# Blocks of x cut to the tokens in use, and yielding weight transfers of 96 and 32 rows, in a decoder layer on eight cores

### What is the reference?

```python
u = rmsnorm(h, g_mix)
z = u @ w_in                       # 2048 x 7184: HGRN2 q, f, i, g; GLA q, k, v, r; gate code
...                                # gated linear recurrences over the whole history, per head
h = h + y @ w_out                  # 2048 x 2048
m = rmsnorm(h, g_mlp) @ w_up       # 2048 x 8192
h = h + square(relu(m)) @ w_down   # 8192 x 2048
gate = sigmoid(rmsnorm(h, g_ple) @ w_pg)
h = h + gate * (p @ w_pp)
return rmsnorm(h, g_final)
```

### What does the change do?

The x blocks of a core hold only the columns from its first token on (512, 384, 256 or 128 a row tile), packed, and the engines read them so. The yielding transfers have 96 and then 32 rows; the window grows from 63 to 75 blocks on cores 1 and 5 and from 12 to 15 on cores 3 and 7. The loads of the first blocks move into the branch of each kind, behind the first piece of the first weight block. Each kind now has a branch of its own for the loads.

```diff
-YIELD_RUN, YIELD_ROWS = 4, 64
-YIELD = {2: (H_UP + 5 * KT, H_DOWN + 5 * DOWN_CHUNKS - 2), 3: (H_UP + 2 * KT, H_UP + 2 * KT + 24)}
+YIELD_RUN, YIELD_ROWS = 4, 96
+YIELD = {2: (H_UP + 5 * KT, H_DOWN + 6 * DOWN_CHUNKS + 6), 3: (H_UP + 2 * KT, H_UP + 2 * KT + 30)}
...
+            def x_rows(n, a, width):
+
+                flat = io["xT"][n].rearrange("q d -> (q d)")[0:P * 4 * width]
+                return flat.rearrange("(a q d) -> a q d", a=a, q=P)
+
+            def w_first(k):
+
+                src = pieces(items[1][1](rooms[slot_of[1]])[1], 4)
+                sp.dma_start(rooms[slot_of[1]][:, k * S:(k + 1) * S], src[k]).then_inc(w_first_landed[k], 16)
...
                 dst = rooms[slot]
+                width = S - STARTS[kind]
                 if first == "x":
-                    src = io["xT"][what]
+                    dst, src = dst[:, 0:4 * width], x_rows(what, 1, width)[0]
...
-                            w = slice(k * S, (k + 1) * S)
-                            sp.dma_start(x_dst[:, w], x_src[k]).then_inc(x_first_landed[k], 16)
-                            sp.dma_start(w_dst[:, w], w_src[k]).then_inc(w_first_landed[k], 16)
+                            sp.dma_start(x_dst[:, k * width:(k + 1) * width], x_src[k]).then_inc(x_first_landed[k], 16)
+                            if k:
+                                w_first(k)
...
             def loads(kind):
 
+                for n in range(n_code):
+                    load(kind, n)
                 n = n_code
...
-            for n in range(n_code):
-                load(n)
+            w_first(0)
             core = sp.partition_id()
             with sp.If(core % 2 < 1):
-                loads(0)
+                with sp.If(core % 4 < 2):
+                    loads(0)
+                with sp.Else():
+                    loads(1)
...
+                def x_room(n):
+
+                    return rooms[slot_of[x_item[n]]][:, 0:4 * (S - t0)].rearrange("q (k t) -> q k t", k=4)
...
-                    act.activation(u[:, k, 0, toks], rooms[slot_of[x_item[k // 4]]][:, k % 4 * S + t0:(k % 4 + 1) * S],
+                    act.activation(u[:, k, 0, toks], x_room(k // 4)[:, k % 4, :],
                                    ACT.Identity, scale=col(C_MIX + k)).then_inc(u_hi_ready, 1)
...
-                    x = rooms[slot_of[x_item[k // 4]]][:, k % 4 * S + t0:(k % 4 + 1) * S]
+                    x = x_room(k // 4)[:, k % 4, :]
```

More of the change, by code:

```diff
@@ L558, in wait_room, with load @@
                         sp.wait_ge(hk_dve[ROOM_T.index(slot)], 24)
-            def load(n, rows=None):
+            def x_rows(n, a, width):
[4 more added lines that the diff above has]
+                sp.dma_start(rooms[slot_of[1]][:, k * S:(k + 1) * S], src[k]).then_inc(w_first_landed[k], 16)
+            def load(kind, n, rows=None):
                 if rows is None or rows.start == 0:
@@ L572, in load @@
                 if n == 2:
-                    x_dst, x_src = rooms[slot_of[0]], pieces(io["xT"][0], 4)
-                    w_dst, w_src = rooms[slot_of[1]], pieces(items[1][1](rooms[slot_of[1]])[1], 4)
+                    x_dst, x_src = rooms[slot_of[0]], x_rows(0, 4, width)
                     own_src = pieces(src, 2)
@@ L603, in loads @@
                         for m in run:
-                            load(m, rows)
+                            load(kind, m, rows)
                     if not run:
-                        load(n)
+                        load(kind, n)
                     n += max(len(run), 1)
-            for n in range(n_code):
-                load(n)
+            w_first(0)
             core = sp.partition_id()
             with sp.If(core % 2 < 1):
-                loads(0)
+                with sp.If(core % 4 < 2):
+                    loads(0)
+                with sp.Else():
+                    loads(1)
             with sp.Else():
@@ L740, in x_square @@
                     dst = x_sq if n else x_acc
-                    act.activation(by_k(dst), by_k(rooms[slot_of[x_item[n]]]), ACT.Square).then_inc(x_squared, 1)
+                    act.activation(by_k(dst), x_room(n), ACT.Square).then_inc(x_squared, 1)
                 def ln_exp(dst, src, step, count, done, n):
@@ L2333 @@
         padded[:, :, S - upto:] = xT[:, :, :upto]
-        blocks = np.ascontiguousarray(padded.reshape(P, CHUNKS_OF, D).transpose(1, 0, 2))
-        blocks[0] = in_pieces(blocks[0], 4)
+        t0 = STARTS[2 * (core % 2) + core // 2 % 2]
+        blocks = np.zeros((CHUNKS_OF, P * D), np.float32)
+        for n in range(CHUNKS_OF):
+            used = padded[:, 4 * n:4 * n + 4, t0:]
+            used = used.transpose(1, 0, 2) if n == 0 else used
+            blocks[n, :used.size] = used.reshape(-1)
+        blocks = blocks.reshape(CHUNKS_OF, P, D)
         in_maps.append({"in_xT": blocks, "in_xT_own": np.ascontiguousarray(xT[:, :, upto - OWN:upto]),
```

### What did one profiled run look like?

How to read it: one execution, slowest core, us unless ns; L and a number is a source line. 1 busy time by engine, 2 the same in 40 slices (tenths; PEclk the granted TensorE clock), 3 DMA queues, 4 the chain that set the end, 5 groups by cost and what they waited for, 6 DMA issues and landing times.

```text
span 865.7 us, 12283 instructions; the slowest of 8 cores (840.3 to 865.7 us)
## 1 busy us (share of the span) xinstructions
PE 828.5 (96%) x3718; PEld 626.7 (72%) x3718; DVE 664.2 (77%) x792; ACT 546.1 (63%) x721; POOL 59.0 (7%) x59
## 2 busy tenths in 40 slices
PE   7999999999999999999999999999999999998894
PEld 5887878788888888888865666676768666764453
DVE  4766879997676764467759998989888898886772
ACT  5833776644645663357539777777777677776581
POOL 0000214410000031100000000000000000000022
PEclk9999999999999999999999999999999999999998
DMA  8964444344353544449999899999999999999991
GB/s 254 330 226 145 158 140 153 135 146 146 128 164 105 156 144 162 142 145 329 392 390 413 305 409 399 394 424 418 386 419 368 426 423 345 330 341 342 332 330 33
DMA packets 34495, 236.54 MB, mean 273 GB/s; under 512 B 3824, under 2 KB 4080, under 8 KB 6512
## 3 DMA queue, kind: packets, MB, share of 16 engines
q1 hardware_dynamic: 34272, 235.07, 74.1%
q10 hardware_dynamic: 144, 0.52, 0.2%
HBM read 235.06 MB, written 0.52 MB: 272 GB/s over the span
## 4 chain that ended last, share of the span: by engine, by line
PE 68%; DVE 10%; issue 7%; ACT 6%; SPq 4%; DMA 4%; POOL 0%; ACTq 0%; DVEq 0%; POOLq 0%
PE ps L1854 6%; PE ps L1856 6%; PE ps L1855 6%; PE ps L2054 5%; PE ps L2093 5%; PE ps L2055 5%; DVE lo L1163 5%; PE ps L2094 4%; PE ps L2052 4%; SPq L591 4%; DMA raw<-in_w_pg 4%; PE ps L2090 4%; PE ps L1849 3%; ACT w_hi L715 3%; PE ps L1851 3%
## 5 line engine op out<-in xcount | busy, mean ns | idle before, releaser
L1163 DVE TENSOR_TENSOR lo<-raw,w_hi 128x1024 fp32r<-128x1024 f32 x376 | 450.9, 1239 | 106.5 <-ACT w_hi L715 105.5
L715 ACT ACTIVATE w_hi<-raw 128x1024 fp32r<-128x1024 f32 x378 | 381.5, 1051 | 113.5 <-PE ps L1856 33.5
L1854 PE MATMUL ps<-u,w_hi 128*128 128x512 f32 x320 | 126.9, 397 | 2.8 <-DVE lo L1163 2.8
L1856 PE MATMUL ps<-u,lo 128*128 128x512 f32 x320 | 124.9, 390 | 0.0
L1855 PE MATMUL ps<-u,w_hi 128*128 128x512 f32 x320 | 124.7, 390 | 0.0
L2093 PE MATMUL ps<-w_hi,a_stat 128*128 128x512 f32 x216 | 94.5, 438 | 6.7 <-DVE lo L1163 6.6
L2054 PE MATMUL ps<-w_hi,x_stat 128*128 128x512 f32 x212 | 92.7, 437 | 2.2 <-DVE lo L1163 2.0
L2094 PE MATMUL ps<-lo,a_stat 128*128 128x512 f32 x216 | 84.8, 392 | 0.0
L2055 PE MATMUL ps<-lo,x_stat 128*128 128x512 f32 x212 | 83.2, 392 | 0.0
L1854 PEld LDWEIGHTS ps<-u,w_hi 128*128 128x128 f32 x320 | 60.1, 188 | 17.1 <-issue 5.2
L1856 PEld LDWEIGHTS ps<-u,lo 128*128 128x128 f32 x320 | 60.1, 188 | 12.8
(11 more groups left out here) (234 smaller groups left out, 1089.6 us busy)
## 6 DMA issues: line engine op xcount, KB each, us to landing
raw<-in_w_up SPq DMA_DIRECT2D x64, 1024.0 KB, 9.4
raw<-in_w_down SPq DMA_DIRECT2D x64, 1024.0 KB, 10.1
raw<-in_w_in SPq DMA_DIRECT2D x54, 1024.0 KB, 5.8
raw<-in_w_out SPq DMA_DIRECT2D x16, 1024.0 KB, 9.2
raw<-in_w_pg SPq DMA_DIRECT2D x15, 1024.0 KB, 33.8
raw<-in_xT SPq DMA_DIRECT2D x3, 1024.0 KB, 16.2
raw<-in_xT SPq DMA_DIRECT2D x4, 256.0 KB, 7.1
raw<-in_w_in SPq DMA_DIRECT2D x4, 256.0 KB, 7.6
```

The costliest lines, as they stand in the source:

```text
L715: act.activation(stage(kind, hf), raw_half(hf), ACT.Copy).then_inc(w_hi_ready, 1)
L1163: v.tensor_tensor(lo_half(hf), raw, hi.bitcast(F32), ALU.subtract).then_inc(w_lo_ready, 1)
L1854: pe.matmul(out[:, toks], hi[:, w], u[:, k, 0, toks], start=first, stop=False)
L1856: mm = pe.matmul(out[:, toks], lo[:, w], u[:, k, 0, toks], start=False, stop=last)
```

### What were the times without the change?

| What | Value |
| --- | --- |
| Median of 3 runs (870.07, 868.97, 915.49) | 870.07 us |
| The profiled execution: time, span of its slowest core (4) | 867.28 us, 865.7 us |
| Spans of cores 0, 1, 2, 3 | 864.7, 862.2, 852.5, 840.3 us |
| Spans of cores 4, 5, 6, 7 | 865.7, 862.7, 849.6, 843.7 us |
| Mean granted TensorE clock, cores 0, 1, 2, 3 | 0.996, 0.901, 0.994, 0.982 |
| Busy on core 4: TensorE, VectorE, ScalarE, GpSimd | 828.5, 664.2, 546.1, 59.0 us |
| HBM read by core 4 | 235.06 MB, 272 GB/s over the span |

### What did the forecast say?

Loads were taken to set the end, with core 0's DMA engines full and its end unchanged; 2 us from smaller x blocks and 2 from the better pair total gave 866 us, range 854 to 878.

### Did it help?

Change in run time: +1.2%.

The changed kernel took 882.14 us (878.14 to 892.34, 5 runs) against 870.07: ratio 1.0124, 95% interval 1.0095 to 1.0152. It is slower, by about 11 us, and beyond the forecast range of 854 to 878.

What follows compares the result with a forecast made beforehand.

Steps and rivals of the forecast that it cites:

- The rate of a yielding block: On core 1, 96-row transfers touch all ports: about 250 GB/s per yielding block, more than 216 and less than 333.
- The length of yielding on cores 1 and 5: Core 1: 75 blocks at 250 GB/s take 314 us, the other 31 MB 93, 407 against 437: about 30 us earlier.
- Cores 0 and 4: Core 0, with core 4 in its role: loads take 436 us from the start of yielding; unchanged, still setting the end.
- The x blocks: First 40 us: 3.1 MB less spares core 1 about 9 us; core 0, its TensorE busy throughout, gains 2 us.
- The further 2 us for a better pair total: Gain of 2 us on the time from the pair drawing about 650 GB/s instead of 625 while core 1 yields.
- The other side: Queues still meet one half of the partitions: rate stays 216, 12 blocks cost 20 us against 9 saved, 880 us; slower 0.10.

### Why was the prediction wrong?

What bounds the kernel was read rightly: the late blocks are what both cores of a pair wait for, and holding one back feeds the other. The time was forecast at 866 us, a little below before, and came out at 882.14, above it. Several steps behind that forecast were not borne out, and the first carries the next two.

**The rate of a yielding block was put at about 250 GB/s. It is 210 to 238.** This is the step that failed. With transfers of 96 and 32 rows the two yielding cores drew 223 and 210 GB/s from 420 to 660 us, and 216 with 64 and 64 rows before; in two more profiles with 96/32 rows the rates were 225 and 223, and 223 and 238. So the shape was worth little: the 66 MB of 63 blocks take 10 us less at 223 than at 216 GB/s, and at 250 they would have taken 42 us less; with the short windows cores 1 and 5 ended 9.9 and 10.8 us sooner in 96/32 than in 64/64 rows. The idea was that a 96-row transfer, reaching both halves of the partitions, would run ahead of the 216 of a 64-row half. In 2 us windows of core 5 in the changed kernel it hardly does (length, busy times, clock, DMA share, GB/s last):

```profile
502.00:504.00 2.00, 1.24 (x3) 1.08 (x4) 2.00 (x3) 2.00 (x3) 0.00 (x0) 0.50 1.06 229
504.00:506.00 2.00, 2.00 (x6) 1.52 (x6) 2.00 (x2) 1.19 (x2) 0.00 (x0) 0.50 1.01 209
...
512.00:514.00 2.00, 0.91 (x4) 0.40 (x3) 0.00 (x0) 0.00 (x0) 0.00 (x0) 1.00 1.01 234
514.00:516.00 2.00, 0.00 (x0) 0.00 (x0) 0.00 (x0) 0.00 (x0) 0.00 (x0) 1.00 1.06 180
516.00:518.00 2.00, 0.00 (x0) 0.00 (x0) 0.00 (x0) 0.00 (x0) 0.00 (x0) 0.70 1.01 172
518.00:520.00 2.00, 0.00 (x0) 0.00 (x0) 0.00 (x0) 0.00 (x0) 0.00 (x0) 0.50 1.00 221
```

No window of 500 to 540 us is above 234 (on core 1 slices of 4 us reach 258), the DMA engines are never idle, and short dips to about 170 recur every 20 us, which is one run of four blocks (4.19 MB at 210 GB/s). A stretch at 315, three quarters of the 420 that 128 rows get alone, nowhere shows. The single packets, 8 KB or one row each, say the same: with whole blocks (300 to 380 us) half of them took 309 ns or less and 99% under 400; from 420 to 660 us their median was 620 to 625 ns with 64/64 rows before and 572 and 600 ns with 96/32, and not one of the changed kernel's on cores 1 and 5 took under 400. So no DMA engine had, even for one row of a 96-row transfer, what it has in a whole block. The likely mechanism is that all of them go through the rows of one half before the other, so that 96 rows are 64 rows of one half followed by 32 of the other; that order was inferred from the rates and was not tried by itself. What was tried is the rival, that the partner held the rate down: with the partner at 158 GB/s the 96/32 blocks still came at 222, and 64/64 blocks at 213.

The Trainium skill (SBUF — State Buffer, "Door 1: The DMA port swizzle") says that rows 0 to 63 reach one half of the sixteen ports and 64 to 127 the other. The 213 to 224 GB/s of 64-row halves against the 420 of whole blocks agrees. From this the forecast had taken that 96 rows touch all the ports, and so run faster. The same page of the Trainium skill (under "Can I just issue two DMAs to hit both halves?") says: "The only way to hit all 16 ports is one transfer spanning all 128 partitions." By that a 96-row transfer falls short of a whole one, and the 222 agrees.

**The length of yielding on cores 1 and 5 was taken as 314 us and the whole stretch as 30 us shorter than before.** At the measured rate 75 blocks, 78.6 MB, are 353 us at 223 GB/s and 374 at 210, and the stretch with its remaining 31 MB at 333 is 446 to 467 us against 437: 9 to 30 us later, not 30 earlier. That is what was measured: in the profiled execution core 1, at 223, ended 8 us later than before and core 5, at 210, 28 us later; in the median they ended at 870.3 and 877.9 us against 859.5 and 860.2, 11 and 18 us later. **Main cause:** the 12 further yielding blocks on each of cores 1 and 5. With the windows alone put back (to 63 blocks there and to 12 on cores 3 and 7) the kernel took 870.26 us (ratio to before 1.0009, 0.9982 to 1.0037); with the long windows kept and 64-row halves it took 884.67 (1.0179), and cores 1 and 5 ended 19.0 and 18.4 us later than with the short windows, where the price 12.6 MB x (1/216 - 1/333) is 20.

**Cores 0 and 4 were forecast unchanged and still the last. They ended 9 and 11 us sooner and no longer set the time.** Because its partner goes on yielding, core 0 draws 424 GB/s at 740 us where it drew 333. The forecast gave core 0 only 314 us beside a yielding partner, at 400 GB/s; with the 353 us of 223 GB/s and the 409 of before its 168.8 MB take 426 us instead of 437 (an estimate), and the 11 us agree. The 10 us gained there are real and were worth nothing, as the partner stood only 3 to 7 us behind the end before.

**The x blocks: 9 us spared on cores 1 and 5 and 2 us on core 0.** This term is mis-sized. With the cut x and the new start of the loads alone the kernel took 869.96 us (1.0003 of before, 0.9977 to 1.0029), cores 1 and 5 at 862.0 and 860.4 against 859.5 and 860.2. Neither saving shows: core 1's first x transfer now leaves at 7.8 us instead of 1.5, behind the branch, and from 60 to 200 us the core's loads wait 128 us of 140 for room and so are not what it is short of. The further 2 us for a better pair total do not show either.

**The other side was named:** that the rate stays at 216, the 12 blocks cost 20 us against 9 saved by the smaller x blocks, and the time is 880. Its mechanism is what happened, and its price was right (19.0 and 18.4 us measured). Its time was right in part by luck: the 862.2 and 862.7 us of cores 1 and 5 before, plus 20 and less 9, make 874, and not 880. The 9 us did not show, the rows gave back 11 us on core 1 and 1 us on core 5, and the later of two cores that scatter sets the time, 882.14. No row of before had shown a 96-row transfer, so this side deserved more weight, and the range ended at 878 although its time stood at 880.

### What carries over to other kernels?

When one core is held back so that its partner gains, two ends move in opposite directions, and only the later one counts: before lengthening the hold, compare the slack of the held core (here 3 to 7 us) with its price (12 blocks, 19 us). The new rows alone had widened that slack: with 96/32 rows and 63 blocks cores 1 and 5 ended 15 and 17 us ahead of cores 0 and 4, and the time, set by cores 0 and 4, did not move. Twelve more blocks moved the held cores by +18 and +28 us and their partners by -9 and -11; in proportion the ends would meet after 5 or 6 blocks, at about 862 us in the median (an estimate that no run tried, and that leaves out the scatter). The rate of a new transfer shape is a thing to measure before windows are sized by it: a short stretch in a place where the partner draws little gives it in one profile. A change of two parts that pull apart (with the short windows 96/32 rows gave the held cores some 10 us; the longer windows took 19) is best timed part by part.

### What did the runs show of the hardware?

Transfers of 96 and then 32 rows, 8 KB a row, ran at 210 to 238 GB/s on a core that took 420 with 128 rows, about as slow as 64 and 64 rows (213 to 224). The DMA engines were full in all three (share 1.01 to 1.02). It was so with the partner at 416 GB/s (223) and at 158 (222). A packet of 8 KB took 309 ns in the median with whole blocks, 616 to 629 with 64/64 rows and 555 to 600 with 96/32. Unlike the 64/64 rate (215 to 220 in all five such readings over 240 us), the 96/32 rate differs between profiles and cores, 210 to 238 over the same window; why was not found. A pair drew 639 to 650 GB/s while one core yielded at 223 to 226 (core 0 at 416 and 424), and 665 with both on whole blocks.
